# Where six slices of the adaptive weights are held while a decoder block starts

## The diff under test

Slices 2 to 5 get places of their own in columns of `win` (those of swa q, fox q, nsa q and diff v), so slices 0 to 5 are issued without a wait, and slices 6 and 7 take the two ring slots when slices 0 and 1 were used. The first group of `w_in` (2 MiB) is issued when slice 5 was used and no longer slice 3; the second (1.5 MiB) follows it at once, and the third waits for `x` in place of the second. Semaphores are merged to make room: `s_ld2`, `s_st2` and `s_moe_ld` become uses of `s_side`, and `s_sizes` becomes a link of VectorE's chain.

```diff
+        AREA_COLS = {2: C_SQ, 3: C_FQ, 4: C_NQ, 5: C_DV}
+
+        def ada_area(s):
+            if s in AREA_COLS:
+                return win[:, :, AREA_COLS[s]:AREA_COLS[s] + SL]
+            return ada[:, s % ADA_RING, :, :]
+
+        def ada_loaded(s):
+            if s in AREA_COLS:
+                return s_side[s - 2], 16
+            return s_ada[s % ADA_RING], 16 * (1 if s < 6 else (s - 4) // ADA_RING + 1)
+
+        def area_freed_by(s):
+            return s - 6 if s < 8 else s - ADA_RING
...
-                    if s >= ADA_RING:
-                        sp.wait_ge(s_ada_used, s - ADA_RING + 1)
-                    sp.dma_start(ada[:, s % ADA_RING, :, :], ada_v[:, :, s * SL:(s + 1) * SL]).then_inc(
-                        s_ada[s % ADA_RING], 16)
+                    if s >= 6:
+                        sp.wait_ge(s_ada_used, area_freed_by(s) + 1)
+                    sp.dma_start(ada_area(s), ada_v[:, :, s * SL:(s + 1) * SL]).then_inc(ada_loaded(s)[0], 16)
...
                     if g == 0:
-                        pool.wait_ge(s_ada_used, 4)
-                    elif g == 1:
+                        pool.wait_ge(s_ada_used, 6)
+                    elif g == 2:
                         pool.wait_ge(s_x[3], 32)
...
-                    pe.wait_ge(s_ada[s % ADA_RING], 16 * (s // ADA_RING + 1))
+                    pe.wait_ge(*ada_loaded(s))
...
-                                           ada[:, s % ADA_RING, k, h * P:(h + 1) * P], **ends)
+                                           ada_area(s)[:, k, h * P:(h + 1) * P], **ends)
...
-                    dve.wait_ge(s_ada[s % ADA_RING], 16 * (s // ADA_RING + 1))
+                    dve.wait_ge(*ada_loaded(s))
...
-                dve.tensor_copy(sizes[:, :], counts[0:1, :]).then_inc(s_sizes, 1)
+                link(dve.tensor_copy(sizes[:, :], counts[0:1, :]))
```

More of the change, by code:

```diff
@@ L196, in build @@
         ones_t = cond_wide[0:NH, :, :].rearrange("p k n -> p (k n)")
-        s_ld2 = sem("s_ld2")
+        s_side = [sem(f"s_side{i}") for i in range(4)]
         s_post = sem("s_post")
@@ L208, in build @@
         s_moe_t = sem("s_moe_t")
-        s_st2 = sem("s_st2")
-        s_moe_ld = sem("s_moe_ld")
         s_moe_c = sem("s_moe_c")
@@ L293, in _ @@
                             sp.dma_start(xt[:, t - 4, :], x_v[:, t, :]).then_inc(s_x[t - 4], 16)
-                    if s >= ADA_RING:
-                        sp.wait_ge(s_ada_used, s - ADA_RING + 1)
-                    sp.dma_start(ada[:, s % ADA_RING, :, :], ada_v[:, :, s * SL:(s + 1) * SL]).then_inc(
-                        s_ada[s % ADA_RING], 16)
-                sp.dma_start(pos_rows[:, :], nsa_cmp_pos[0].rearrange("h j d -> (h j) d")).then_inc(s_ld2, 16)
-                sp.dma_start(b1[:, :], nsa_cmp_b1[0].rearrange("h o -> o h"), allow_slow_non_contiguous=True).then_inc(s_ld2, 16)
@@ L301, in _ @@
-                sp.dma_start(w2[:, 1:3, :], nsa_cmp_w2[0].rearrange("h o d -> o h d")).then_inc(s_ld2, 16)
-                sp.dma_start(w2[:, 0, :], nsa_cmp_w2[0, 0]).then_inc(s_ld2, 16)
-                sp.dma_start(bf[:, :], fox_forget_b[0:1, :].to_broadcast([P, NH])).then_inc(s_ld2, 16)
+                    if s >= 6:
+                        sp.wait_ge(s_ada_used, area_freed_by(s) + 1)
+                    sp.dma_start(ada_area(s), ada_v[:, :, s * SL:(s + 1) * SL]).then_inc(ada_loaded(s)[0], 16)
@@ new lines, in _ @@
+                sp.dma_start(pos_rows[:, :], nsa_cmp_pos[0].rearrange("h j d -> (h j) d")).then_inc(s_side[3], 16)
+                sp.dma_start(b1[:, :], nsa_cmp_b1[0].rearrange("h o -> o h"), allow_slow_non_contiguous=True).then_inc(s_side[3], 16)
+                sp.dma_start(w2[:, 1:3, :], nsa_cmp_w2[0].rearrange("h o d -> o h d")).then_inc(s_side[3], 16)
+                sp.dma_start(w2[:, 0, :], nsa_cmp_w2[0, 0]).then_inc(s_side[3], 16)
+                sp.dma_start(bf[:, :], fox_forget_b[0:1, :].to_broadcast([P, NH])).then_inc(s_side[3], 16)
@@ L304, in _ @@
                 for i, v in enumerate((diff_lam_q1, diff_lam_k1, diff_lam_q2, diff_lam_k2)):
-                    sp.dma_start(lam_in[:, i, :], v[0:1, :].to_broadcast([P, 32])).then_inc(s_ld2, 16)
+                    sp.dma_start(lam_in[:, i, :], v[0:1, :].to_broadcast([P, 32])).then_inc(s_side[3], 16)
                 sp.wait_ge(s_ada_used, N_SL)
                 for h in range(2):
-                    sp.dma_start(w1[64 * h:64 * h + 64, :, :], nsa_cmp_w1[0, h].rearrange("(j d) o -> d j o", d=HD)).then_inc(s_ld2, 16)
+                    sp.dma_start(w1[64 * h:64 * h + 64, :, :], nsa_cmp_w1[0, h].rearrange("(j d) o -> d j o", d=HD)).then_inc(s_side[3], 16)
@@ L310, in _ @@
                 sp.wait_ge(s_moe_t, 2)
[L311 to L314, removed]
+                sp.dma_start(moe_rows.rearrange("s (k p) -> (s k) p", p=P), moe_turned[:, :]).then_inc(s_side[0], 16)
+                sp.wait_ge(s_side[0], 32)
@@ L315, in _ @@
+                sp.dma_start(moe_perm[:, :, :], moe_rows.rearrange("s (p k) -> p s k", k=DC)).then_inc(s_side[1], 16)
+                sp.wait_ge(s_side[1], 32)
                 sp.wait_ge(s_cum, 1)
-                sp.dma_start(cum_rows, cum_hl.bitcast(F32)).then_inc(s_st2, 16)
-                sp.wait_ge(s_st2, 32)
+                sp.dma_start(cum_rows, cum_hl.bitcast(F32)).then_inc(s_side[0], 16)
+                sp.wait_ge(s_side[0], 48)
                 for i in range(4):
@@ L418, in _ @@
                         g = WIN_OF_TILE[m]
-                        pe.wait_ge(s_win[g], 16 * len(WIN_LOADS[g]))
+                        pe.wait_ge(s_win[g], 16 * len(WIN_LOADS[g]) )
                     if i >= 2:
@@ L431, in _ @@
                             ada_turn(ada_at(i) - 1)
-                pe.wait_ge(s_ld2, 176)
+                pe.wait_ge(s_side[3], 192)
                 pe.transpose(bank[0:64, 0, 0:64], pos_rows[:, :], ident[0:64, 0:64]).then_inc(s_post, 1)
@@ L640, in lambdas @@
                 def lambdas():
-                    dve.wait_ge(s_ld2, 176)
+                    dve.wait_ge(s_side[3], 192)
                     link(dve.tensor_tensor(lam_in[:, 0, :], lam_in[:, 0, :], lam_in[:, 1, :], ALU.mult))
@@ L868, in build @@
         s_pre = sem("s_pre")
-        s_sizes = sem("s_sizes")
         s_xst = [sem(f"s_xst{i}") for i in range(2)]
```

## The computation

```python
def reference(x, c, ada_w, ada_b, norm_attn_g, norm_moe_g, norm_final_g, w_in, w_out, ...):
    cond = jax.nn.silu(c)                                   # c (1, 1024)
    for l in range(DEPTH):                                  # DEPTH = 1
        mod = (cond @ ada_w[l] + ada_b[l])[:, None, :]      # ada_w (1024, 6144), float32
        sh_a, sc_a, g_a, sh_m, sc_m, g_m = jnp.split(mod, 6, axis=-1)
        h = rms_norm(x, norm_attn_g[l]) * (1 + sc_a) + sh_a # x (1, 1024, 1024)
        p = split_cols(h @ w_in[l], IN_SPLITS)              # w_in (1024, 2704)
        ...                                                 # four kinds of attention, y
        x = x + g_a * y
        h = rms_norm(x, norm_moe_g[l]) * (1 + sc_m) + sh_m
        x = x + g_m * moe_ffn(h, ...)                       # 64 experts, top 2
    return rms_norm(x, norm_final_g)
```

## Where the time went without the edit

| | |
|---|---|
| time, median of 3 runs | 2056.88 us (2054.27 to 2057.6) |
| the profiled execution | 2059.16 us, span 2057.4 us |
| TensorE matmuls busy | 1774.5 us, 86% of the span |
| VectorE / ScalarE / GpSimd busy | 45% / 20% / 16% |
| mean granted TensorE clock | 0.948 |
| 60 to 230 us, TensorE busy | 10.00 of each 10 us but for 80:90 (6.99) and 90:100 (9.03) |
| DMA, last half of the span | 389 to 425 GB/s in most slices |

### Profiler output for the unedited kernel

How to read it: one execution, slowest core, us unless ns; L and a number is a source line. 1 busy time by engine, 2 the same in 40 slices (tenths; PEclk the granted TensorE clock), 3 DMA queues, 4 the chain that set the end, 5 groups by cost and what they waited for, 6 DMA issues and landing times. The chain is left out here.

```text
span 2057.4 us, 36407 instructions
## 1 busy us (share of the span) xinstructions
PE 1774.5 (86%) x11933; PEld 1114.0 (54%) x11934; DVE 921.5 (45%) x2334; ACT 405.1 (20%) x1006; POOL 321.8 (16%) x730
## 2 busy tenths in 40 slices
PE   4899999799999997997787888988799878989970
PEld 3444469677667785554354554455445544544540
DVE  1377321288666775466433223343334333333336
ACT  1200000077665663332000000000000000000002
POOL 0200000114011110000121211121112111211210
PEclk9999999899999998997899999999999999999995
DMA  7865510225542245202499999999999999999986
GB/s 246 306 207 203 137 42 1 43 75 118 118 94 63 63 94 222 113 31 102 166 424 423 424 423 417 404 425 423 421 389 416 424 422 422 402 406 360 419 344 247
DMA packets 107395, 538.91 MB, mean 262 GB/s; under 512 B 20596, under 2 KB 49388, under 8 KB 73508
## 3 DMA queue, kind: packets, MB, share of 16 engines
q1 hardware_dynamic: 87704, 489.90, 62.2%
q0 software_dynamic: 19600, 47.83, 6.3%
HBM read 516.87 MB, written 42.28 MB: 272 GB/s over the span
## 5 line engine op out<-in xcount | busy, mean ns | idle before, releaser
L1274 DVE TENSOR_TENSOR xe_mid<-bank,gain_half 128x512 f32<-128x512 f32 x55 | 38.0, 692 | 484.5 <-PE bank L1227 483.5
L1263 PE MATMUL bank<-wd_all,act_t 128*64 128x512 f32 x880 | 201.0, 597 | 35.3 <-ACT act_t L1296 34.2
L1243 PE MATMUL bank<-y,xe_t 128*64 128x256 f32 x1600 | 193.7, 404 | 42.3 <-DMA y<-in_exp_w_up 41.6
L1280 ACT ACTIVATE act_h<-bank 128x256 f32<-128x256 f32 (+1 forms) x64 | 26.5, 415 | 956.0 <-PE bank L1243 753.8
L423 PE MATMUL bank<-y,win 128*128 128x512 f32 x480 | 209.2, 593 | 1.9 <-issue 1.0
L1243 PEld LDWEIGHTS bank<-y,xe_t 128*64 128x64 f32 x1600 | 138.6, 146 | 107.2 <-issue 65.0
L1243 PE MATMUL bank<-wg,xe_t 128*64 128x256 f32 x960 | 128.9, 428 | 47.2 <-DMA y_t<-in_exp_w_up 45.2
L1306 POOL TENSOR_TENSOR pool_idle<-ones 128x1 f32<-128x1 f32 x254 | 48.7, 192 | 761.2 <-DVE y_t L1302 628.6
L2070 ACT ACTIVATE x<-x,low 128x128 f32<-128x128 f32 (+3 forms) x224 | 148.7, 664 | 43.4 <-DVE low L2132 41.7
L423 PEld LDWEIGHTS bank<-y,win 128*128 128x128 f32 x480 | 90.7, 191 | 109.3 <-issue 107.7
L1243 PEld LDWEIGHTS bank<-wg,xe_t 128*64 128x64 f32 x960 | 88.4, 155 | 97.8 <-issue 71.6
(11 more groups left out here) (313 smaller groups left out, 2351.1 us busy)
## 6 DMA issues: line engine op xcount, KB each, us to landing
wd_all<-in_exp_w_down SPq DMA_DIRECT2D x64, 2048.0 KB, 21.6
wg<-in_exp_w_gate SPq DMA_DIRECT2D x32, 2048.0 KB, 14.8
y<-in_exp_w_gate SPq DMA_DIRECT2D x32, 2048.0 KB
y<-in_exp_w_up SPq DMA_DIRECT2D x32, 2048.0 KB
y_t<-in_exp_w_up SPq DMA_DIRECT2D x32, 2048.0 KB, 21.5
x<-in_ada_w SPq DMA_DIRECT2D x24, 1024.0 KB, 5.3
qk_rows<-x POOLq DMA_DIRECT2D x28, 512.0 KB, 3.2
x<-in_x SPq DMA_DIRECT2D x16, 512.0 KB, 9.4
```

The source lines that it names most:

```text
L1243: mm = pe.matmul(gate_up[buf][h * HB:(h + 1) * HB, i, 0:DF // 2], rows_of_chunk(k, full), w[:, k, h * DF // 2:(h + 1) * DF // 2], **ends)
L1263: mm = pe.matmul(bank[half * HB:(half + 1) * HB, DOWN, :], flat[:, at:at + HB], w, **ends)
```

## Measured

Run time went down by 0.59%.

The changed kernel takes 2046.83 us (median of 13 runs, 2043.26 to 2054.33), the kernel before 2057.04 us in as many. The ratio is 0.9941, 95% interval 0.9924 to 0.9958: 12.1 us less (0.0059 of 2057), between 8.6 and 15.6; the two medians alone differ by 10.2. The page reads almost as before: mean granted clock 0.952 for 0.948, TensorE busy 1770.3 us. Nearly the whole difference sits at the front. First the windows of the changed kernel that answer to the earlier trace rows; the columns are the same.

A forecast was written before the change was run, and what follows sets the result against it. The front was taken as bound by the slices' arrival; faster loads less contention start the first row tile at 49 to 52 us against 57.17, 5 to 8 earlier, likeliest 7, giving 2050 us, between 2045 and 2056.5.

The forecast's parts named there:

- What bounds the kernel: Before the first row tile: arrival of the slices bounds the kernel; later TensorE is busy, so gains move the end one for one.
- What the change removes: While slices load: idling of the DMA engines goes; at 344 GB/s slice 5 arrives near 29.5 us, used near 32.
- the contention: Slices 6 and 7 against w_in groups 0 and 1: slice 7 arrives at 39 to 42.5 us, not 35.5.
- the amount: When w_in groups 0 and 1 are issued at 32 us, some 1.2 MB of slices 6 and 7 are left.
- the sharing: From 32 us slices 6 and 7 get half of 344 GB/s, taking 7 us, or a third, taking 10.5.
- The clock: At slice 7, only in the strongest opposite case: lower clock, 3.68 us, slice 7 ends at 51, time about 2058.5 us.
- The second group: At tile 4: the second w_in group coming earlier brings nothing more, since tile 4 waited for the turning of x.

## Looking back

### Why the prediction missed the size

**What bounds the kernel.** It was said that the kernel waits at its front for the slices and that TensorE is busy from there on, so that a gain moves the end one for one. Right: the first row tile starts 12.75 us earlier, the token tiles 13.0, the last row 13.4, and the time falls by 12.1 us (8.6 to 15.6).

**What the change removes.** It was said that the DMA engines idle while slices wait for a slot, and that at 344 GB/s slice 5 would be used near 32 us. They now move 362 and 357 GB/s in the windows from 10 to 30 us, and slice 5 is used at 31.2. Right, a little low.

**The failed step: the contention.** It was said that when the first two groups of `w_in` are issued at 32 us, "some 1.2 MB of slices 6 and 7 are left", that the two share the DMA engines from then on, and that slice 7 then arrives at 39 to 42.5 us, so that only 5 to 8 us are gained. Slice 7 landed at 34.99 us. The rest of the sum holds: without contention it had slice 7 at 35.5, and with its own 2.3 and 7.4 us behind 34.99 the first row tile comes to 44.7, where 44.42 was measured. In the trace of the changed kernel the slices' queue (q1) moves this much from 32 to 34 us, and the group's (q0) this much:

```profile
q1 hardware_dynamic: 365, 0.36, 56.3%
q0 software_dynamic: 12, 0.05, 28.0%
```

From 34 to 44 us q1 moves another 0.01 MB and q0 3.61 MB. So 0.37 MB were left and not 1.2, and the group, issued at 31.87 us, moved its first packet at 33.68, when all but 0.02 of a slice were through. Both parts of the step failed, the amount and the sharing.

The sharing is the graver one. It did not begin with the issue of the group. With the two ring slots kept and only the first group issued later, at 36.99 us, 1.6 MB of slices 6 and 7 were still to move, more than the 1.2 MB of the forecast; the group moved nothing for 4.1 us, and the slices' queue moved 1.45 MB from 37 to 41 us, its full rate. In every trace of this case the group's first packet waited until the slices issued in full before it had moved but for 0.13 of a slice at most. So 1.2 MB left at the issue would not, by these traces, have brought the contention that was priced. Why the group waits is not shown.

The amount was off by 0.8 MB. The forecast put the end of slice 0's bytes at 14.1 us, where TensorE met it, and added 3.05 us for each slice. In the kernel before, q1 had moved this much by 14.1 us:

```profile
q1 hardware_dynamic: 2246, 3.71, 76.8%
```

Without the 2.13 MB of `x` and parameters these are 1.58 MB, so half of slice 1 was in already. From 14.1 to 32 us the slices' queue of the changed kernel moved 6.38 MB, 356 GB/s and not 344, which is another 0.2 MB. The DMA engines run ahead of what TensorE shows because a slice counts as loaded when its last share has landed. Of slice 7 fifteen of sixteen shares had landed by 34.15 us, and the last landed at 34.99. The Trainium skill, "DMA: Bandwidth & Descriptors", section "Anatomy of one DMA — SWDGE (gpsimd) path", puts most of a load's fixed time of about 2 us down to waiting until the last byte is confirmed; this slice goes through the other path, and its trace has 0.5 us, from its last packet of data at 34.47 to 34.99.

The contention itself is real where the group is issued early enough. With the first group issued at 24.93 us, at slice 3's use, before slice 7's issue had ended, and the places kept, slice 7 started at 41.8 and the first row tile at 51.2, 6.0 us earlier than before and not 12.75. That lies in the forecast's 5 to 8, but in another kernel, and with one packet of 1.0 KB for each of 4.1 KB in place of half of the bytes.

**The clock.** The forecast gave it no term of its own, and the gain of 12.75 us is 11.56 us of earlier landing of slice 7 and 1.19 us of TensorE. In the kernel before it took 3.68 us for slice 6 after 7.44 us of idling, and began slice 7 1.24 us after it had landed; now each of the last six slices takes 1.97 us, with a granted clock of 1.00 in the windows around them, and slice 7 is begun 0.05 us after it has landed. The forecast counted from the landing of slice 7 and so had this part in its sum.

**The second group.** It was said that its earlier load brings nothing. Right: with that part undone the first row tile started at 44.2 us and the kernel took 2044.6 us.

**The main cause**, then: the slices no longer wait for a slot, and slices 6 and 7 are issued before the first group of `w_in` and so arrive before it flows: slice 7 lands at 34.99 us in place of 46.55. It takes both. The group later, alone, moves the first row tile by 4.9 us (to 52.3), the places alone by 6.0 (to 51.2), the two together by 12.75 (to 44.4), or 13.0 without the second group. The two single shifts sum to 10.9, less than 12.75. With the ring kept and the group late, slices wait for their slots while the DMA engines have room (busy 51% from 24 to 26 us and 29% from 34 to 36); with the places and an early group, what is left of them shares the engines with its packets.

What stays open is the rule by which the queues share. The group's first packet waited for the slices issued in full before it. A slice in its queue before that first packet got every second packet from then on; one issued at it or behind it got next to none. Why one share of a slice lags behind the other fifteen is open too.

### What to carry to other kernels

Where the next work waits for a stream of loads, two things have to hold: enough places that the queue never runs dry, and no bulk load on another queue until the last of the stream has been issued; in these traces that was enough, even with 1.6 MB still to move. Look at bytes per queue in windows of 2 us and at the landing of the last share, not only at the waits of the reader: loads run ahead of what the reader shows, here by half a slice or more, and so a load issued "when slice 5 was used" met 0.4 MB and not 1.2. Undo the parts one at a time before crediting one, too: here each of two was worth less than half of both.

### What the runs showed of the hardware

- Between two busy queues the packets alternated one for one (455 to 446 from 30 to 36 us), while the bytes went 4 to 1, since the packets of GpSimd's load were 4.1 KB and those of SyncE's slices 1.0 KB.
- A load issued by SyncE while GpSimd's was flowing moved almost nothing: 30 packets against 379 in 4 us, 63 against 327 in the kernel before, where it was issued within 0.1 us of that load's first packet.
- Between GpSimd's issue of the group and its first packet lay 1.8 to 4.8 us in seven traces (31.87 to 33.68 the shortest, 24.93 to 29.75 and 25.49 to 30.33 the longest), and each time the slices whose issue had ended before it were through but for 0.13 of a slice at most. With 1.6 MB of them left it waited 4.1 us.
- A slice landed in sixteen shares, and in these two traces one lagged: fifteen of slice 7 by 34.15 us with the last at 34.99 in the changed kernel, and fifteen of slice 6 by 32.49 with the last at 37.91 in the kernel with the places and the early group.
- Halving the columns of that load left its packets at 3.9 KB.
- The same 32 matmuls took 1.97 us at a granted clock of 1.00 and 3.68 us behind an idle stretch of 5.2 to 7.4 us; behind one of 2.04 us, with the first group late and the ring kept, they took 3.57.
